# Attention scores with high and low query parts stacked on the partitions, and the output gate's SiLU on ScalarE

**Profile.** One profiled execution on the slowest core, in us unless ns is written; L12 is line 12 of the kernel. 1 busy time (PEld: TensorE's weight loads), 2 busy tenths in 40 slices (PEclk: granted clock), 3 DMA queues, 4 the chain that ended last, 5 costly groups with the idle time before them and its releaser, 6 DMA issues.

```text
span 1190.1 us, 23002 instructions
## 1 busy us (share of the span) xinstructions
PE 1169.5 (98%) x8962; PEld 1149.6 (97%) x8962; DVE 884.3 (74%) x1508; ACT 531.3 (45%) x1188; POOL 244.1 (21%) x190
## 2 busy tenths in 40 slices
PE   9999999999999999999999999999999999999997
PEld 9899989899999999999999999999999999999997
DVE  4988587675668756799777888888887575567676
ACT  6766656755242554555222323222222335455533
POOL 1000010101020000000123356665764020000011
PEclk9999999999998999999999999999999999999999
DMA  9421101006474334252445557667775285676745
GB/s 299 128 91 37 36 19 38 19 2 108 55 104 112 91 126 116 82 160 61 136 154 160 183 196 249 229 209 246 234 241 165 90 276 182 212 249 196 231 103 109
DMA packets 173483, 170.64 MB, mean 143 GB/s; under 512 B 23000, under 2 KB 125160, under 8 KB 172848
## 3 DMA queue, kind: packets, MB, share of 16 engines
q1 hardware_dynamic: 171200, 166.00, 47.1%
q0 software_dynamic: 2176, 3.18, 1.7%
HBM read 117.59 MB, written 52.58 MB: 143 GB/s over the span
## 4 chain that ended last, share of the span: by engine, by line
PE 80%; DVE 11%; ACT 3%; issue 3%; DMA 1%; SPq 0%; DVEq 0%; ACTq 0%
PE pair L2012 34%; PE pair L2052 17%; PE pair L1754 12%; PE pair L1971 7%; PE pair L2114 1%; PE pair L1883 1%; PE pair L1829 1%; DMA mix<-x_cols_dram 1%; DVE ast L2440 1%; DVE hqk L2322 1%; PE pair L1844 1%; DVE w_lo L2535 1%; DVE hqk L2327 1%; PE pair L1868 1%; PE pair L1848 1%
## 5 line engine op out<-in xcount | busy, mean ns | idle before, releaser
L2012 PE MATMUL pair<-act_hi,w_hi 128*128 128x258 f32 x704 | 199.1, 283 | 1.1 <-DVE u_tmp L2685 1.1
L2012 PE MATMUL pair<-act_lo,w_hi 128*128 128x258 f32 x704 | 198.6, 282 | 0.0
L2012 PE MATMUL pair<-act_hi,w_lo 128*128 128x258 f32 x704 | 198.6, 282 | 0.0
L2052 PE MATMUL pair<-a_ring,w_hi 128*128 128x258 f32 x1056 | 191.6, 284 | 0.5 <-DVE mix L2745 0.4
L1754 PE MATMUL pair<-act_hi,w_hi 128*128 128x344 f32 x528 | 178.3, 338 | 1.3 <-DVE act_lo L2185 0.7
L1754 PE MATMUL pair<-act_hi,w_lo 128*128 128x344 f32 x528 | 170.1, 322 | 0.0
L1754 PE MATMUL pair<-act_lo,w_hi 128*128 128x344 f32 x528 | 169.9, 322 | 0.0
L2052 PEld LDWEIGHTS pair<-a_ring,w_hi 128*128 128x128 f32 x1056 | 163.1, 189 | 1.5 <-DVE mix L2745 0.8
L1226 ACT ACTIVATE w_hi<-rawx 128x512 fp32r<-128x512 f32 (+2 forms) x97 | 68.7, 708 | 198.5 <-PE pair L2012 82.7
L2012 PE MATMUL pair<-s_hi,w_hi 128*128 128x258 f32 x528 | 149.3, 283 | 0.0
L2012 PE MATMUL pair<-mix_r,w_hi 128*128 128x258 f32 x528 | 149.3, 283 | 0.0
(11 more groups left out here) (374 smaller groups left out, 2639.6 us busy)
## 6 DMA issues: line engine op xcount, KB each, us to landing
raw<-w_up_dram SPq DMA_DIRECT2D x26, 512.0 KB, 5.2
a_in<-h_sums SPq DMA_DIRECT2D x44, 258.0 KB, 3.6
rawx<-w_gate_dram SPq DMA_DIRECT2D x22, 512.0 KB, 5.2
w_quarter<-w_down_dram SPq DMA_DIRECT2D x44, 256.0 KB, 3.8
w_sums<-w_quarter SPq DMA_DIRECT2D x44, 256.0 KB, 4.7
rawx<-w_sums SPq DMA_DIRECT2D x44, 256.0 KB, 3.8
raw<-w_in_dram SPq DMA_DIRECT2D x18, 512.0 KB, 4.0
h_scratch<-mix SPq DMA_DIRECT2D x23, 258.0 KB, 2.1
```

Of the source, the lines that this page charges most:

```text
L2012: mm = pe.matmul(pair[psum_pair(n)][:, s, 0:QW], a[:, r, half + k, :], b, start=(k == 0 and i == 0), stop=(k == 3 and i == 2))
L2052: mm = pe.matmul(dpair(mt)[:, s, 0:a.shape[1]], b[:, cut], a, start=(m == 0 and n == 0), stop=(m == HALVES - 1 and n == 2))
```

**Timings so far.**

| what | value |
|---|---|
| median of 3 runs | 1191.6 us (1188.88 to 1191.85) |
| profiled execution, its own time | 1191.92 us |
| its span | 1190.1 us |
| TensorE matmuls busy | 1169.5 us (98%) |
| VectorE busy | 884.3 us (74%) |
| ScalarE busy | 531.3 us (45%) |
| GpSimd busy | 244.1 us (21%) |
| chain that ended last, by engine | PE 80%, DVE 11%, ACT 3%, issue 3% |

**Task.**

```python
s = jnp.einsum('bnqhgd,bnkhd->bnhgqk', qb, kk) * (HEAD_DIM ** -0.5)
...
o = o * lax.rsqrt(jnp.mean(o * o, axis=-1, keepdims=True) + EPS) * rec_norm.astype(F32)
o = o.reshape(B, T, REC_VWIDTH) * jax.nn.silu(rg.astype(F32))
...
x = x + _rmsnorm(ffn, g_post_ffn)
```

**Patch.** The high and low parts of an item's queries now stand on opposite halves of the partitions in one tile, one stationary tile per key group; the high keys of a group are copied to both halves. One product with the high keys then gives high by high plus low by high, and one with the low keys (zero on the other half) gives high by low: four products of 256 columns in place of three of 512. Preparing an item takes two copies and two subtractions, each on 64 partitions. The memset of the high keys on GpSimd falls away, and four key copies per chunk take the place of two. The output gate's SiLU is one function on ScalarE in place of a tanh there and a multiply on VectorE, with the factor in the norm changed to match. At the end, TensorE's sum of squares of the last block stands two row steps sooner in its program.

```diff
-    q_hi, oo = at("q_hi", [P, 2, P], F32R, at_mix + 5 * 4 * ROWS)
-    q_lo, oo = at("q_lo", [P, 2, P], F32R, oo)
+    q_parts, oo = at("q_parts", [P, 2, NKV, P], F32R, at_mix + 5 * 4 * ROWS)
+    def group(g):
+        return slice(HD * g, HD * g + HD)
...
-        pool.memset(k_hi[:].bitcast(F32), 0.0).then_inc(sem("pool_set"), 1)
...
-                    ins = act.activation(th[:, s % 2, part], z, ACT.Tanh, scale=0.5)
+                    ins = (act.activation(th[:, s % 2, part], z, ACT.Silu) if kind == "rg" else
+                           act.activation(th[:, s % 2, part], z, ACT.Tanh, scale=0.5))
...
                     for g in range(NKV):
-                        h = slice(HD * g, HD * g + HD)
-                        ins = copy(k_hi[h, g, cols(c)], kraw[h, cols(c)])
+                        copy(k_hi[group(g), g, cols(c)], kraw[group(g), cols(c)])
+                        ins = copy(k_hi[group(1 - g), g, cols(c)], kraw[group(g), cols(c)])
...
-                    copy(q_hi[:, e, :], mix[:, t, P * j:P * j + P]).then_inc(sem("q_high"), 1)
+                    for g in range(NKV):
+                        ins = copy(q_parts[group(g), e, g, :], mix[group(g), t, P * j:P * j + P])
+                    ins.then_inc(sem("q_high"), 1)
...
-                    for n, (a, b) in enumerate(((q_hi, k_hi), (q_hi, k_lo), (q_lo, k_hi))):
-                        mm = pe.matmul(out[:, :, k0:], a[:, e, :], b[:, :, P * (j - 1) + k0:P * (j + 1)], start=(n == 0), stop=(n == 2))
+                    for g in range(NKV):
+                        for n, b in enumerate((k_hi, k_lo)):
+                            mm = pe.matmul(out[:, g, k0:], q_parts[:, e, g, :], b[:, g, P * (j - 1) + k0:P * (j + 1)],
+                                           start=(n == 0), stop=(n == 1))
...
-                if n == 0 and v == FULL + HALVES + TOGETHER + 3:
+                if n == 0 and v == FULL + HALVES + TOGETHER + 1:
...
-                z = gate_input(u)[0][1]
-                then(dve.scalar_tensor_tensor(out=th[:, s % 2, :], in0=th[:, s % 2, :], scalar=1.0, in1=z, op0=ALU.add, op1=ALU.mult))
...
-            then(dve.tensor_scalar(orstd[:], orstd[:], 0.25, None, ALU.mult))
+            then(dve.tensor_scalar(orstd[:], orstd[:], 0.5, None, ALU.mult))
...
-                    dve.tensor_tensor(q_lo[:, e, :], mix[:, t, P * j:P * j + P], q_hi[:, e, :].bitcast(F32), ALU.subtract)\
-                        .then_inc(sem("q_low"), 1)
+                    for g in range(NKV):
+                        ins = dve.tensor_tensor(q_parts[group(1 - g), e, g, :], mix[group(g), t, P * j:P * j + P],
+                                                q_parts[group(g), e, g, :].bitcast(F32), ALU.subtract)
+                    ins.then_inc(sem("q_low"), 1)
```

More of the change, by code:

```diff
@@ L1366, in _ @@
                     act.wait_ge(sem("rope"), ROPE_UNITS.index(unit_index("k", 0, c)) + 1)
-                    if c == 0:
-                        act.wait_ge(sem("pool_set"), 3)
                     for g in range(NKV):
-                        h = slice(HD * g, HD * g + HD)
-                        ins = copy(k_hi[h, g, cols(c)], kraw[h, cols(c)])
+                        copy(k_hi[group(g), g, cols(c)], kraw[group(g), cols(c)])
+                        ins = copy(k_hi[group(1 - g), g, cols(c)], kraw[group(g), cols(c)])
                     ins.then_inc(sem("k_high"), 1)
@@ L1431, in _ @@
                     if h == 0 and not a:
-                        act.wait_ge(sem("pool_set"), 4 + CH)
+                        act.wait_ge(sem("pool_set"), 3 + CH)
                     copy(irow[:, 4 * a:4 * a + 4, :], BR.rearrange("p (b d) -> p b d", b=4)).then_inc(sem("i_rows"), 1)
@@ L2248, in keys_low @@
             dve.wait_ge(sem("k_high"), c + 1)
-            dve.wait_ge(sem("pool_set"), 4 + c)
+            dve.wait_ge(sem("pool_set"), 3 + c)
             for g in range(NKV):
@@ L2436, in _ @@
                     if n == 0 and h == 0:
-                        dve.wait_ge(sem("pool_set"), 4 + CH)
+                        dve.wait_ge(sem("pool_set"), 3 + CH)
                     decay(h, n)
@@ L2467, in _ @@
                 if step[0] == "ks_t":
-                    dve.wait_ge(sem("pool_set"), 5 + CH)
+                    dve.wait_ge(sem("pool_set"), 4 + CH)
                     dve.wait_ge(sem("at_out"), NITEM)
@@ L2508, in _ @@
                     then(dve.reciprocal(sst[0:n, 7:8], sst[0:n, 6:7]))
-                    dve.tensor_scalar(px[0:n, :], BP[0:n, 0:P], sst[0:n, 7:8], 0.25, ALU.mult, ALU.mult).then_inc(sem("so_norm"), 1)
+                    dve.tensor_scalar(px[0:n, :], BP[0:n, 0:P], sst[0:n, 7:8], 0.5, ALU.mult, ALU.mult).then_inc(sem("so_norm"), 1)
                 if step[0] == "r_cols":
```

**Predicted.** TensorE's program order and pace were taken to bound the kernel from 60 to about 410 us. Saved 5.9 and 1 us, given back 2 to 4: 3 to 5 us less, likeliest 1187.8 us, range 1182.5 to 1193.0.

**Effect.** The kernel needs nearly the same time, 0.36% more.

The changed kernel takes 1195.2 us (median of 8 runs, 1194.3 to 1196.6) beside 1191.7 us (8 runs, 1188.9 to 1193.9): a ratio of 1.0036, interval 1.0027 to 1.0046, so slower by 0.36%, 4.3 us by that ratio; the two medians lie 3.5 us apart. The profiled execution took 1194.31 us, its span is 1192.5 us.

A forecast was written before the change was run, and what follows sets the result against it.

The forecast's parts named there:

- what is given back: Extra copies and subtractions on ScalarE and VectorE: 2 to 4 us lost, from 30 to 60 and 150 to 200 us.
- the stretches with slack: Outside 30 to 60 and 150 to 200 us: idle time of VectorE and ScalarE takes the extra operations, no cost.
- The head: From 30 to 60 us, VectorE busy 29.02 of 30 us: items and extra key copies cost 1 to 2 us.
- The saving: Attention's score products on TensorE: four take 0.48 us against 0.69, 0.21 us less per item, 5.9 us in all.
- TensorE's own pace: From 60 to about 410 us: TensorE's program order and pace bound the kernel, VectorE and ScalarE only where ticks lack slack.
- 28 items: Attention items with two key blocks, each taken to save 0.21 us; the four first ones hardly change.
- Gates and sum: Gates lose twelve VectorE operations, 6.2 us, mostly slack: about 1 us gained late in the projection; sooner sum at end: nothing.
- The slower end that was named: VectorE's wait for two ScalarE copies stops TensorE 0.4 us in most of 32 items: 12.8 us lost, 1197.5 us; slower 0.15.

**Why the prediction was wrong.**

(TensorE's program of the input projection has 132 ticks of 12 products each; where ticks are named, it is the start of a tick's first product in one profiled execution of each kernel that is compared.)

**The outcome and its cause.** A fall to 1187.8 us was forecast; the kernel rose from 1191.7 to 1195.2 us. The main cause is the preparation of the queries and keys on ScalarE and VectorE. With all of it undone in the changed kernel, which then has one copy and one subtraction per item, two key copies per chunk, and still the four products, the gates and the sum, it took 1184.3 us, 0.9946 of before against 1.0036: 10.7 us. With the query part alone undone it took 1186.5 us, 0.9965 of before, so 8.4 us of it are the queries. Some of this may go by way of TensorE's clock: the granted share was 0.9958 in the mean of the changed kernel's runs and 0.9978 with the preparation undone, by estimate 2.4 us at most (0.0020 of 1190 us).

**The step that failed: what is given back.** Two to four us were put down for the extra operations, 1 to 2 us each from 30 to 60 us and in the recurrence; they measured 10.7 us. The count of operations and their lengths were right: 64 subtractions of 0.286 us where 32 took 0.291 us, and 64 copies of 0.306 us where 32 took 0.301 us.

The Trainium skill, page "VectorE: DVE Perf Modes", section "The TRN2 errata", gives an fp32 `tensor_tensor` add (N+151)/0.96 ns and found it exact at N of 512 and 2048. At N = 128 that is an estimate of 291 ns, with no term for the number of partitions; this trace agrees, with subtractions of 0.291 us on 128 partitions and 0.286 us on 64.

Mis-sized was what 0.3 us on each engine does where a chain runs through both. Between ticks 29 and 55 it costs TensorE nothing (the gap between the changed kernel and the one with the preparation undone stays at 6.1 us), as forecast for the stretches with slack. Between ticks 55 and 80, where the recurrence of the first heads runs beside attention, it costs 6.9 us: 4.0 us up to tick 65 (about 154 to 196 us), for which 1 to 2 us were put down, and 2.9 us behind tick 70 (about 216 to 258 us), for which nothing was. In the kernel before, the chain of waits (start us, us, what) goes through one copy and one subtraction and is back with the projection's products soon after:

```profile
169.15 0.30 ACT q_hi L1226
...
169.47 0.29 DVE q_lo L2373
...
171.56 1.13 PE pair L1883 x8
172.69 1.89 PE pair L1754 x12
```

At the same place in the changed kernel it is not, and stays on VectorE and ScalarE until 195 us:

```profile
173.47 0.20 ACT q_parts L1227
173.68 0.32 ACT q_parts L1227
174.02 0.28 DVE q_parts L2376
174.32 0.29 DVE q_parts L2376
174.64 0.81 DVE r_q L2307 x2
175.45 0.60 DVE hqk L2329
```

Two copies, then two subtractions, then the gate and the recurrence's step, one after the other: VectorE's program has the subtraction ahead of the step for which TensorE waits, and the subtraction stands for the copies. From the first copy to the end of the last subtraction it is 1.14 us where the kernel before has 0.61, so such an item pays nearly both extras, 0.53 us. VectorE's mean busy share before, 39.5 of 50 us from 150 to 200 us, hid that: its idle time there was nearly all waits of its own, 5.2 us for TensorE and 3.6 us for the query copies, and an operation that stands ahead of the step awaited lengthens the chain all the same. Undone on one engine only, the extras cost 2.5 us (the second copy left in) and 3.7 us (the second subtraction left in), so neither engine alone is the cause. With the preparation undone as a whole, the chain is back with TensorE as before and ticks 55 to 80 take 97.4 us (104.3 changed, 97.5 before).

**The head, 1 to 2 us forecast.** Between ticks 16 and 29 the preparation cost 5.2 us. A wait of TensorE for the low parts of the projection's input (its third chunk of 344 columns) grew from 0.7 to 2.8 us, and its granted clock was at half for about 6.6 us from 30 to 60 us, which the kernel before did not have there; at half the pace that alone is up to 3.3 us. The key copies make much of that wait, yet with them alone undone the kernel took 1194.9 us, 1.0031 of before. The wait fell to 1.0 us and these ticks ran at full clock, but waits of 1.9 us behind the query preparation came at once, and ticks 16 to 29 still took 39.6 us, 3.5 more than with all preparation undone (36.1). The execution was 2.4 us ahead of the changed kernel's at tick 80 and lost that later, at half clock for up to 1.7 us of it; why the median of nine runs shows no gain stays open.

**The saving, 5.9 us forecast.** Its rate was right: the four products stand for 0.47 us on the chain where three stood for 0.69 us. Where TensorE sets the pace it arrives: with the preparation undone, ticks 16 to 55 are 3.6 us shorter than before ((151.40 - 42.15) - (147.62 - 42.00)), and the 17 full items there at 0.22 us make 3.7 us. Between ticks 55 and 80 the same kernel gains only 0.1 us, though 11 full items are worth 2.4 us: in the recurrence the chain runs through VectorE and ScalarE, and shorter products on TensorE do not shorten it. The premise that TensorE's own pace bounds the kernel from 60 to about 410 us fails here in the kernel before already, where the projection's products are 13.6% of the chain. So 28 items were counted where 17 count.

**Gates and sum, 1 us and nothing forecast.** Together they gave 2.9 us (1.0060 of before with the scores' change alone, 1.0036 with all). The sum, put at nothing because TensorE's products end last, is worth 1.5 us of it: the end now comes 5.5 us after the last product, not 7.1. What ends last is not the last products' rows but the columns that are scaled by the root of that sum and stored from GpSimd, four stores that now start 6.9 us ahead of the last product's end (1180.07 and 1186.97 us) where they started 5.5 us ahead (1177.53 and 1183.05). Before, then changed:

```profile
1177.53 4.88 POOL L1208 DMA_DIRECT2D y_cols_out<-mix  x4 [19.94 <-DVE mix L2802]
```

```profile
1180.07 4.88 POOL L1209 DMA_DIRECT2D y_cols_out<-mix  x4 [18.57 <-DVE mix L2806]
```

The remaining 1.4 us go to the gates by subtraction. From tick 110, behind which the gates lie, to tick 131 the changed kernel took 1.7 us less than the one with the scores' change alone, both at full clock, which agrees.

**The slower end that was named.** A slower kernel at 1197.5 us was put down as the less likely end: VectorE, waiting in order for two ScalarE copies, makes TensorE stand 0.4 us in most of the 32 items. The direction was right and the mechanism in part. The second copy left in alone costs 2.5 us, the second subtraction alone 3.7; the 13 items between ticks 29 and 55 cost nothing, and the cost lies in a few stretches. With the scores alone changed the kernel took 1198.4 us on a chip where before took 1190.3; that this lies near 1197.5 is luck, as a price per item that holds in most items was not found.

**What to carry to other kernels.**

An operation cut in two by partitions cost twice here, so stacking parts on partition halves to save products is paid for by the engines that fill the halves; count their operations first. Price an extra operation not by the mean slack of its engine but by whether, in program order, it stands ahead of something that the bounding engine waits for, stage by stage. A saving on the bounding engine counts only in stages where it is not itself waiting, and taking away the largest wait gives less than its length when a next wait stands right behind it: half of the gain was gone four ticks later.

**What the runs showed of the hardware.**

In the two profiled executions TensorE's granted clock fell to half, 1.2 GHz instead of 2.4, at different places before the end, for about 10 us in each: 0.89 of 30 us and 0.96 of 45 us in the changed kernel, 0.79 of 296 to 304 us, 0.72 of 358 to 364 us and 0.66 of 369 to 374 us in the kernel before, each time twice the missing share. In the kernel before it fell at 298 us, at the end of two waits of 0.9 and 1.0 us; with the key copies alone undone it fell too, at 305 us, behind the same two waits; in the changed kernel the same two waits, at 305 and 307 us, were not followed by a fall. What decides it stays open here.

So two profiled executions can differ by some us in one stretch for this reason. The changed kernel's lag shrank from 9.1 us at tick 80 to 4.2 us at tick 131. From tick 80 to 131 the kernel before took 160.7 us with those 10 us at half clock, the one with the scores' change alone, whose gates are the same, 158.0 us at full clock, and the changed kernel 155.8 us, also at full clock. About 2.7 of the 4.9 us are therefore the clock's, and the rest, 2.2 us, comes mostly with the gates.
